# The remainder of a rounded weight: VectorE's subtraction, or an accumulating DMA

## The chip, the cores and the metric

The kernel runs on one core of a Trainium2 chip. The metric is the device time of one execution in microseconds: the median of 3 runs, 2380.43 us (2377.82 to 2381.09).

## The reference

One inference step of two layers of an encoder, in fp32, for 512 frames of a new stream and 32 frames of a running one (544 columns in all), model width 2048, 16 heads of 128. Layer 0 mixes by stick-breaking attention, layer 1 by a gated linear recurrence (HGRN2). Cut to what matters here:

```python
for layer in range(DEPTH):                              # 2
    hp = rms_norm(xp, norm_w[layer]); hs = rms_norm(xs, norm_w[layer])
    # qa, ka, va, g = split(h @ w_in[layer], 4): (544 x 2048) @ (2048 x 8192)
    op = mixer(hp) * silu(g)                            # attention or recurrence, by head
    xp = xp + op @ w_out[layer]                         # (544 x 2048) @ (2048 x 2048)
    xs = xs + osm @ w_out[layer]
```

The outputs are the two streams, the new keys and values of layer 0 and the states of layer 1.

## The kernel before

**Three products for one.** TensorE multiplies in the fp32r format. To keep fp32's precision, each factor is split: a rounded part (hi) and the remainder (lo = raw - hi). A product of weights and activations is then hi x hi + hi x lo + lo x hi (`part`, L467). The activations `act_hi` and `act_lo` (16 row tiles of 128 x 544) are split once per stage; the weights are split as they stream through.

**Halves.** The weights come in halves of 512 KB: eight row tiles of one tile of 128 output columns (128 partitions x 1024 elements). Two halves make an output tile. Halves are numbered by g through the whole kernel: per layer 16 heads x 8 halves (q, k, v and gate of one head, two each), and then 32 halves of `w_out`, in pairs of output tiles of 4 halves; 320 in all. Each of the three tensors `w_raw`, `w_hi`, `w_lo` has a ring of 4 slots (RING, L53); half g uses slot g mod 4. A half is 48 matmuls of 272 columns.

**The chain of a half, before.** SP loads `w_raw` (`half`, L314) when half g-4 of the slot has its remainder (`lo_ready`). ScalarE writes `w_hi` (`hi`, L786) when TensorE is through with half g-4 (`half_done`) and the load has landed. VectorE writes `w_lo` (`lo`, L1139) when `hi_ready` counts the half, and counts `lo_ready`. TensorE waits for `lo_ready` ahead of the half (`half_ready`, L478). In the loops ScalarE and VectorE prepare half g+AHEAD (L54: 3) at step g, that is before the other work of that step.

**The order of each engine is written by hand.** A head is eight steps u = 0 to 7 on every engine. TensorE does half u of the next head and then a piece of the mixer of this head (`mixer_stage`); ScalarE and VectorE do, in each step, first the split of a coming weight half, and then their piece of the mixer. The heads 0 to 14 are a hardware loop. The last head (`for u in range(-1, 7)`) has no next head; TensorE fills the time between its mixer pieces with the first products of the output stage, activation tile k by k, according to LAST_FILL (L77), and waits for the remainder of each activation tile (`act_lo_ready`). There the rounded activations are written by ScalarE in groups (LAST_SPLIT, L73), their remainders k = 0 to 2 and 15 by VectorE, and k = 3 to 14 by GpSimd, one after the other (`split_last`, L444). g0 is the first output half of the layer; the halves g0 to g0+3 belong to the first pair of output tiles.

**Output stage.** Pairs i = 0 to 7. When a tile of a pair is done, VectorE adds the old residual (L1533). In layer 0, ScalarE then scales the tile for the next layer, squares it and stores it (`out_tile`, L1091), and GpSimd adds up the squares (`add_squares`, L434); in layer 1 it is transposed by TensorE, copied by ScalarE and stored (`put_y`). SP loads the next old residuals when a tile has been written, ahead of the weights of the next pair.

**Start.** x is loaded in pieces, transposed, scaled, squared and split, tile by tile (k = 0 to 15), while the products of the first four halves start three tiles behind. START_SPLITS (L69) says after which k ScalarE and VectorE split the first halves. GpSimd makes constants until 13.5 us and then adds up squares.

Of the kernel before, what the change touches and what calls it, by code (L numbers as in the profile page):

```python
# [37 lines left out]
H = 16  # L38
# [15 lines left out]
AHEAD = 3  # L54
# [23 lines left out]
             {-1: [], 0: [], 1: range(0, 4), 2: [4, 5], 3: [6, 7, 8], 4: [9, 10], 5: [11, 12], 6: [13, 14]}]  # L78

# [26 lines left out]
def encoder_step(nc, x_prompt, x_sample, cache_k, cache_v, state_hgrn, norm_w, w_in, w_out, q_norm_w, k_norm_w,  # L106
# [4 lines left out]
    with ExitStack() as ctx:  # L111
# [12 lines left out]
        w_hi = sb("w_hi", [P, RING, KH, P], F32R)  # L124
        w_lo = sb("w_lo", [P, RING, KH, P], F32R)
# [121 lines left out]
        hi_ready = sem("hi_ready"); lo_ready = sem("lo_ready"); half_done = sem("half_done")  # L247
# [43 lines left out]

        def added(l, n):

            return n + (l * LAYER_TILES + 4 * H + 1)
# [94 lines left out]
        def _(pool):  # L389
# [63 lines left out]
            split_last(0)  # L453

            pool.wait_ge(o_ready, H)
            ch.done(pool.memset(sq_sum, 0.0))
            ch.wait()
            with pool.Fori(0, KT) as i:
                add_squares(i + KT, x_sq)
            split_last(1)  # L460

        @block.tensor
        def _(pe):
# [14 lines left out]
            def half_ready(g, t, kh):  # L478
                pe.wait_ge(lo_ready, g + 1)
# [3 lines left out]
            def half(g, slot, t, par, kh, wait_act=None):  # L483

                half_ready(g, t, kh)
# [218 lines left out]
            for k in range(KT + LAG):  # L704
                if k < KT:
                    start_turn(k)
                if k >= LAG:
                    f = k - LAG
                    for par in range(2):
                        if f % KH == 0:  # L710
                            half_ready(par + 2 * (f // KH), par, f // KH)
# [9 lines left out]
            for l in range(2):  # L721
# [20 lines left out]
                for u in range(-1, 7):  # L742
                    if u >= 0:
                        mixer_stage(l, H - 1, u)
                    for k in LAST_FILL[l][u]:
                        for par in range(2):
                            if k % KH == 0:
                                half_ready(g0 + par + 2 * (k // KH), t0 + par, k // KH)
# [30 lines left out]
        def _(act):  # L779
# [6 lines left out]
            def hi(g, slot):  # L786
# [7 lines left out]
            def raw_count(g, slot):  # L794
                if isinstance(g, int):
                    return 16 * (g // RING + 1)
                return (g - slot) * 4 + 16
# [207 lines left out]
            hi(6, 2)  # L1005
# [18 lines left out]
            for l in range(2):  # L1024
# [39 lines left out]
                for u in range(-1, 7):  # L1064
# [5 lines left out]
                    act_split(LAST_SPLIT[l][u])  # L1070
                    if u == 1:
# [492 lines left out]
```

## Time and profile before

| | |
|---|---|
| median of 3 runs | 2380.43 us |
| profiled execution: span from the first to the last instruction | 2378.9 us |
| TensorE, VectorE, ScalarE, GpSimd busy | 2339.8, 1252.8, 1016.0, 96.3 us |
| bytes moved by DMA | 211.29 MB, mean 89 GB/s |

The profile is of one execution, and its own time is the span and a little around it; the span lies within the scatter of the three runs, 1.5 us below their median. Busy time of TensorE is the time in which a matmul is in its pipeline, and counts waits between matmuls only when they are longer than that. In the rows, PE is TensorE, DVE VectorE, ACT ScalarE, POOL GpSimd, SP SyncE; a q behind a name is the engine's queue of DMA issues. The number behind an L is a line of the kernel. All of ScalarE's operations go through one helper and have its line, L784: they are told apart by what they write.

### The profile page before, as it was taken

How to read it: one execution, taken by the hardware profiler on the slowest of the kernel's cores; microseconds unless marked ns; L12 is line 12 of the kernel's file. 1: busy time of each engine (PE TensorE's matmuls, PEld its weight loads, DVE VectorE, ACT ScalarE, POOL GpSimd, SP SyncE). 2: the span in 40 equal slices, each digit the busy share in tenths (PEclk: the TensorE clock that was granted, in tenths of full speed). 3: DMA queues.
4: the chain of work that ended last, by engine and by line, in shares of the span. 5: the costliest groups of instructions: out<-in, count | busy, mean ns of one | idle time of the engine just before them, and what ended most of it. 6: DMA issues, size and time to landing. Idle time of an engine off the chain costs nothing. (4 is left out here: it accounts for less than half of the span.)

```text
span 2378.9 us, 46268 instructions
## 1 busy us (share of the span) xinstructions
PE 2339.8 (98%) x18457; PEld 2313.1 (97%) x18457; DVE 1252.8 (53%) x2277; ACT 1016.0 (43%) x1386; POOL 96.3 (4%) x95
## 2 busy tenths in 40 slices
PE   7999999999999999999999999999999999998999
PEld 6999999999999999899999999999999999997999
DVE  6444444444444444432457777777777777777221
ACT  5444444444444444532344444444444444444221
POOL 6000000000000000311100000000000000003000
PEclk9999999999999999999999999999999999998999
DMA  7333222222222332264532222222222222211542
GB/s 233 100 87 87 86 84 84 84 84 84 84 85 85 87 88 77 62 162 118 135 91 74 74 74 74 69 71 73 72 68 73 74 74 74 74 47 55 150 117 78
DMA packets 388088, 211.29 MB, mean 89 GB/s; under 512 B 9091, under 2 KB 378294, under 8 KB 388022
## 3 DMA queue, kind: packets, MB, share of 16 engines
q1 hardware_dynamic: 340182, 181.19, 26.8%
q10 hardware_dynamic: 47872, 29.64, 4.1%
q8 instruction: 22, 0.36, 0.1%
q14 instruction: 12, 0.10, 0.0%
HBM read 186.41 MB, written 24.38 MB: 89 GB/s over the span
## 5 line engine op out<-in xcount | busy, mean ns | idle before, releaser
L474 PE MATMUL psum<-act_hi,w_hi 128*128 128x272 f32 x5120 | 1081.0, 292 | 12.3 <-DVE act_lo L1151 4.0
L474 PE MATMUL psum<-act_hi,w_lo 128*128 128x272 f32 x5120 | 1062.6, 289 | 0.0
L474 PE MATMUL psum<-act_lo,w_hi 128*128 128x272 f32 x5120 | 1059.3, 288 | 0.0
L1142 DVE TENSOR_TENSOR w_lo<-w_raw,w_hi 128x1024 fp32r<-128x1024 f32 x320 | 400.7, 1252 | 858.3 <-ACT w_hi L784 858.1
L474 PEld LDWEIGHTS psum<-act_hi,w_hi 128*128 128x128 f32 x5120 | 805.3, 189 | 15.6 <-DVE w_lo L1142 4.1
L474 PEld LDWEIGHTS psum<-act_lo,w_hi 128*128 128x128 f32 x5120 | 807.7, 189 | 0.0
L474 PEld LDWEIGHTS psum<-act_hi,w_lo 128*128 128x128 f32 x5120 | 803.2, 190 | 0.0
L784 ACT ACTIVATE w_hi<-w_raw 128x1024 fp32r<-128x1024 f32 x320 | 338.0, 1057 | 683.9 <-PE psum L474 640.3
L784 ACT ACTIVATE work<-work 128x544 f32<-128x544 f32 (+2 forms) x368 | 261.3, 723 | 320.8 <-DVE work L1265 206.9
L784 ACT ACTIVATE work<-psum 128x512 f32<-128x512 f32 (+4 forms) x256 | 109.7, 483 | 149.4 <-PE psum L465 116.0
L450 POOL TENSOR_TENSOR act_lo<-full,act_hi 128x544 fp32r<-128x544 f32 x24 | 37.1, 1547 | 1910.8 <-DVE act_lo L1151 1882.5
L595 PE MATMUL psum<-work 128*128 128x64 f32 x768 | 100.0, 273 | 3.6 <-DVE work L1271 3.6
L595 PEld LDWEIGHTS psum<-work 128*128 128x128 f32 x768 | 94.5, 193 | 6.0 <-issue 2.3
L1159 DVE TENSOR_TENSOR Y<-psum,rstd_x 128x544 f32<-128x544 f32 x126 | 90.5, 718 | 8.7 <-ACT rstd_x L784 6.3
L784 ACT ACTIVATE work<-work,one_c 128x544 f32<-128x544 f32 (+1 forms) x80 | 78.2, 977 | 2.1
L1533 DVE TENSOR_TENSOR work<-psum,work 128x544 f32<-128x544 f32 x32 | 23.2, 724 | 92.6 <-PE psum L474 92.6
L784 ACT ACTIVATE work<-Y 128x1088 f32<-128x1088 f32 x64 | 56.3, 879 | 21.9 <-PE psum L577 21.9
L784 ACT ACTIVATE sp_hi<-work 128x1376 fp32r<-128x1376 f32 x32 | 43.4, 1356 | 48.1 <-DVE work L1195 46.7
L1284 DVE COPY_PREDICATED work<-level_mask,psum 128x64 f32<-128x64 int32 x384 | 61.1, 239 | 0.0
L465 PE MATMUL psum<-ident,work 128*128 128x128 f32 (+2 forms) x289 | 48.0, 274 | 7.0 <-DMA work<-in_hgrn_norm_w 3.7
L439 POOL TENSOR_TENSOR work<-work 128x544 f32<-128x544 f32 x32 | 47.1, 1473 | 169.8 <-ACT work L784 169.1
L1271 DVE TENSOR_TENSOR work<-work 128x272 f32<-128x272 f32 (+1 forms) x112 | 50.6, 452 | 0.0
(204 smaller groups left out, 1711.7 us busy)
## 6 DMA issues: line engine op xcount, KB each, us to landing
w_raw<-in_w_in SPq DMA_DIRECT2D x256, 512.0 KB, 4.0
w_raw<-in_w_out SPq DMA_DIRECT2D x64, 512.0 KB, 6.6
out<-work ACTq DMA_DIRECT2D x48, 256.0 KB, 2.4
x_residual<-work ACTq DMA_DIRECT2D x32, 272.0 KB, 3.8
work<-x_residual SPq DMA_DIRECT2D x32, 272.0 KB, 2.9
full<-in_x_prompt SPq DMA_DIRECT2D x3, 1024.0 KB, 11.2
work<-in_cache_k ACTq DMA_DIRECT2D x16, 128.0 KB, 2.2
work<-in_cache_v ACTq DMA_DIRECT2D x16, 128.0 KB, 4.0
```

The lines of the kernel that those rows point to most:

```text
L439: pool.tensor_tensor(sq_sum, sq_sum, squares, ALU.add).then_inc(x_summed, 1)
L450: pool.tensor_tensor(act_lo[:, k, :], full[:, k, :], act_hi[:, k, :].bitcast(F32), ALU.subtract).then_inc(act_lo_ready, 1)
L465: return pe.matmul(out, in_, ident[0:n, 0:n], is_transpose=True, start=True, stop=True, **kw)
L474: mm = pe.matmul(acc[par][:, j, :], w[:, slot, k % KH, :], a[:, k, j * HT:(j + 1) * HT], start=(k == 0 and n == 0), stop=(k == KT - 1 and ...
L595: mm = pe.matmul(M[bank][:, b * 64:(b + 1) * 64], x[:, b * P:(b + 1) * P], rhs, start=True, stop=True)
L784: return nc.scalar.activation(out, in_, f, **kw)
L1142: dve.tensor_tensor(w_lo[:, slot], w_raw[:, slot], w_hi[:, slot].bitcast(F32), ALU.subtract).then_inc(lo_ready, 1)
L1159: dve.tensor_tensor(Y[:, j, :].rearrange("p (a t) -> p a t", a=2), acc[j % 2], rstd_x[:].rearrange("p (a t) -> p a t", a=2), ALU.mult).the ...
L1271: dve.tensor_tensor(x2, cut(qs)[1], d2, ALU.mult).then_inc(r_x, 1)
L1284: ins = dve.copy_predicated(dst, msk, src)
L1533: dve.tensor_tensor(x_new[par].rearrange("p (a t) -> p a t", a=2), acc[par], x_old[par].rearrange("p (a t) -> p a t", a=2), ALU.add).then_ ...
```

## The change

The remainder is made in another place. ScalarE reads a raw half twice: it writes the negated rounded copy into `w_lo` and the rounded copy into `w_hi`. GpSimd then issues a DMA that adds `w_raw` to `w_lo` where it lies, so that `w_lo` = raw - hi. VectorE has no part in it any more. What goes with it:

- `lo_ready` becomes four semaphores `lo_added`, one per slot, that the DMA counts. SP's loads and TensorE's halves wait for them.
- AHEAD becomes 2.
- GpSimd has the issues of all 320 halves in its queue, between its other work: in the start loop ahead of `add_squares`, in the last heads between the subtractions of the activations (LAST_LO says ahead of which k), in the output stage of layer 0 between the sums of squares.
- In the last heads ScalarE splits half g0+2 after step u = 0; the out pairs split from pair 1 on.

```diff
-AHEAD = 3
+AHEAD = 2
+LAST_LO = [{3: 2, 4: 3, 12: 4}, {3: 2, 6: 3, 8: 4}]
...
@@ SP @@
-                    sp_eng.wait_ge(lo_ready, g - RING + 1)
+                    sp_eng.wait_ge(lo_added[slot], of_slot(g - RING, slot))
...
@@ GpSimd @@
-            for n in range(KT):
-                add_squares(n, (x_sq, x_sq_b)[n % 2])
+            def lo(g, slot):
+                pool.wait_ge(hi_ready, g + 1)
+                pool.sem_inc(lo_begun, 1)
+                pool.dma_start(w_lo[:, slot], w_raw[:, slot], accum_op=ALU.add).then_inc(lo_added[slot], 16)
+
+            for n in range(KT + 1):
+                if n in START_SPLITS:
+                    g = START_SPLITS.index(n)
+                    lo(g, g % RING)
+                if n < KT:
+                    add_squares(n, (x_sq, x_sq_b)[n % 2])
...
             def split_last(l):
                 base = (2 * l + 1) * KT
+                g0 = l * LAYER_HALVES + IN_HALVES
                 for k in range(DVE_SPLITS, KT - 1):
+                    if k in LAST_LO[l]:
+                        lo(g0 + LAST_LO[l][k], LAST_LO[l][k] % RING)
                     pool.wait_ge(act_hi_ready, base + k + 1)
                     pool.wait_ge(act_lo_ready, base + k)
...
+                lo(g0 + 5, 1)
...
+                    with pool.Fori(1, KT // 2) as i:
+                        for u in range(4):
+                            out_lo(l, i, u)
+                            if u >= 2:
+                                add_squares(i * 2 + (KT + u - 2), x_sq)
...
@@ TensorE @@
-            def half_ready(g, t, kh):
-                pe.wait_ge(lo_ready, g + 1)
+            def half_ready(g, slot, t, kh):
+                pe.wait_ge(lo_added[slot], of_slot(g, slot))
...
@@ ScalarE @@
-                act.wait_ge(raw_loaded[slot], raw_count(g, slot))
+                act.wait_ge(raw_loaded[slot], of_slot(g, slot))
+                func(w_lo[:, slot], w_raw[:, slot], ACT.Copy, scale=-1.0)
                 func(w_hi[:, slot], w_raw[:, slot], ACT.Copy).then_inc(hi_ready, 1)
...
-            hi(6, 2)
...
                     act_split(LAST_SPLIT[l][u])
+                    if u == 0:
+                        hi(g0 + 2, 2)
                     if u == 1:
                         hi(g0 + 3, 3)
...
-                        if not ((first and u < 3) or (last and l == 1 and u + AHEAD >= 4)):
+                        if not (first or (last and l == 1 and u + AHEAD >= 4)):
...
@@ VectorE @@
-            def lo(g, slot):
-                dve.wait_ge(hi_ready, g + 1)
-                dve.tensor_tensor(w_lo[:, slot], w_raw[:, slot], w_hi[:, slot].bitcast(F32), ALU.subtract
-                                  ).then_inc(lo_ready, 1)
```

(VectorE's calls of `lo` and `split_ahead` go as well.)

## Rows read from the trace of the kernel before

**Rows 1.** The page, busy us by engine, share of the span, instructions.
```profile
PE 2339.8 (98%) x18457; PEld 2313.1 (97%) x18457; DVE 1252.8 (53%) x2277; ACT 1016.0 (43%) x1386; POOL 96.3 (4%) x95
```

**Rows 2.** Windows: stretch, its length, busy us (instructions) by engine, clock, DMA share, GB/s.
```profile
0.00:26.00 26.00, 14.15 (x56) 11.33 (x57) 12.17 (x20) 11.40 (x19) 18.46 (x43) 1.00 0.90 293
...
110.00:950.00 840.00, 840.00 (x6603) 831.42 (x6602) 347.02 (x400) 371.00 (x454) 0.00 (x0) 1.00 0.30 85
...
1010.00:1182.00 172.00, 170.34 (x1358) 169.93 (x1358) 53.97 (x47) 51.48 (x65) 20.82 (x16) 1.00 0.54 143
...
1232.00:2125.00 893.00, 893.00 (x7193) 886.77 (x7192) 634.37 (x1517) 402.86 (x584) 0.00 (x0) 1.00 0.25 72
2125.00:2196.00 71.00, 59.62 (x423) 57.71 (x421) 51.35 (x109) 33.43 (x56) 17.93 (x12) 0.90 0.14 41
```

**Rows 3.** Waits of TensorE, longest first: releaser, us in total, times, longest.
```profile
PE psum L627 <- DVE own_lo L1332: 4.2, 1, 4.2
```

**Rows 4.** Groups of instructions: busy us, mean ns of one, idle before, releaser.
```profile
L1142 DVE TENSOR_TENSOR w_lo<-w_raw,w_hi 128x1024 fp32r<-128x1024 f32 x320 | 400.7, 1252 | 858.3 <-ACT w_hi L784 858.1
L784 ACT ACTIVATE w_hi<-w_raw 128x1024 fp32r<-128x1024 f32 x320 | 338.0, 1057 | 683.9 <-PE psum L474 640.3
```

**Rows 5.** DMA: a queue's packets, MB, share; issues with KB and us to landing.
```profile
q1 hardware_dynamic: 340182, 181.19, 26.8%
...
w_raw<-in_w_in SPq DMA_DIRECT2D x256, 512.0 KB, 4.0
w_raw<-in_w_out SPq DMA_DIRECT2D x64, 512.0 KB, 6.6
...
full<-in_x_prompt SPq DMA_DIRECT2D x3, 1024.0 KB, 11.2
```

**Rows 6.** Timeline (start us, us, what), a head of layer 1: ScalarE, then TensorE.
```profile
1598.21 1.04 ACT L784 ACTIVATE w_hi<-w_raw 128x1024 fp32r<-128x1024 f32 x1
...
1609.95 0.50 PE L474 MATMUL psum<-act_hi,w_hi 128*128 128x272 f32 x2
```

**Rows 7.** Timeline of the start: GpSimd, ScalarE, TensorE.
```profile
13.45 4.61 POOL L439 TENSOR_TENSOR work<-work 128x544 f32<-128x544 f32 x3
13.53 1.05 ACT L784 ACTIVATE w_hi<-w_raw 128x1024 fp32r<-128x1024 f32 x1
...
19.19 0.82 PE L474 MATMUL psum<-act_hi,w_hi 128*128 128x272 f32 x2 [3.79 <-DVE w_lo L1142]
```

**Rows 8.** Timeline, last head of layer 0: ScalarE, GpSimd, TensorE.
```profile
976.56 0.73 ACT L784 ACTIVATE work<-work,one_c 128x544 f32<-128x544 f32 x1
...
980.34 13.11 POOL L450 TENSOR_TENSOR act_lo<-full,act_hi 128x544 fp32r<-128x544 f32 x8 [6.93 <-ACT act_hi L784]
...
984.01 1.04 ACT L784 ACTIVATE w_hi<-w_raw 128x1024 fp32r<-128x1024 f32 x1
...
995.42 0.33 PE L465 MATMUL psum<-ident,work 128*128 128x128 f32 x1 [1.66 <-DVE sp_lo L1200]
```

**Rows 9.** Timeline of ScalarE, entry of layer 1.
```profile
1189.07 1.99 ACT L784 ACTIVATE w_hi<-w_raw 128x1024 fp32r<-128x1024 f32 x2
1194.46 1.06 ACT L784 ACTIVATE w_hi<-w_raw 128x1024 fp32r<-128x1024 f32 x1 [3.40 <-PE psum L474]
```

**Rows 10.** Timeline, last head of layer 1: VectorE, ScalarE, TensorE.
```profile
2152.45 1.60 DVE L1271 TENSOR_TENSOR work<-work 128x272 f32<-128x272 f32 x1
...
2172.35 1.06 ACT L784 ACTIVATE w_hi<-w_raw 128x1024 fp32r<-128x1024 f32 x1 [3.90 <-PE psum L474]
...
2176.13 1.08 PE L595 MATMUL psum<-work 128*128 128x64 f32 x8 [1.56 <-DVE work L1271]
...
2182.34 1.93 DVE L1142 TENSOR_TENSOR w_lo<-w_raw,w_hi 128x1024 fp32r<-128x1024 f32 x1 [2.06 <-ACT w_hi L784]
```

**Rows 11.** Timeline, one pair of layer 0's output stage: VectorE, ScalarE.
```profile
1059.00 0.72 DVE L1533 TENSOR_TENSOR work<-psum,work 128x544 f32<-128x544 f32 x1 [1.02 <-PE psum L474]
...
1061.16 1.05 ACT L784 ACTIVATE w_hi<-w_raw 128x1024 fp32r<-128x1024 f32 x1
```

More of the change, by code:

```diff
@@ L246, in encoder_step @@
         raw_loaded = [sem(f"raw_loaded{i}") for i in range(RING)]
-        hi_ready = sem("hi_ready"); lo_ready = sem("lo_ready"); half_done = sem("half_done")
+        hi_ready = sem("hi_ready"); lo_begun = sem("lo_begun"); lo_added = [sem(f"lo_added{i}") for i in range(RING)]; half_done = sem("half_done")
         evacuated = sem("evacuated")
@@ L290, in encoder_step, with of_slot @@
         NL = len(LEVELS)
+        def of_slot(g, slot):
+            if isinstance(g, int):
+                return 16 * (g // RING + 1)
+            return (g - slot) * 4 + 16
         def added(l, n):
@@ L451, in split_last, with in_lo, out_lo @@
                                        ).then_inc(act_lo_ready, 1)
[L453 to L460, printed above, removed]
+                lo(g0 + 5, 1)
+            def in_lo(l, h, u):
+                lo(h * HEAD_HALVES + (l * LAYER_HALVES + u + AHEAD), (u + AHEAD) % RING)
+            def out_lo(l, i, u):
+                lo(i * 4 + (l * LAYER_HALVES + IN_HALVES + u + AHEAD), (u + AHEAD) % RING)
+            for l in range(2):
+                for u in range(0 if l else 4, HEAD_HALVES):
+                    in_lo(l, 0, u)
+                with pool.Fori(1, H) as h:
+                    for u in range(HEAD_HALVES):
+                        in_lo(l, h, u)
+                split_last(l)
+                if l == 0:
+                    pool.wait_ge(o_ready, H)
+                    ch.done(pool.memset(sq_sum, 0.0))
+                    ch.wait()
+                    for par in range(2):
+                        add_squares(par + KT, x_sq)
+                    with pool.Fori(1, KT // 2) as i:
[3 more added lines that the diff above has]
+                                add_squares(i * 2 + (KT + u - 2), x_sq)
+                else:
+                    with pool.Fori(1, KT // 2 - 1) as i:
+                        for u in range(4):
+                            out_lo(l, i, u)
+                    for u in range(4 - AHEAD):
+                        out_lo(l, KT // 2 - 1, u)
         @block.tensor
@@ L483, in half @@
             def half(g, slot, t, par, kh, wait_act=None):
-                half_ready(g, t, kh)
+                half_ready(g, slot, t, kh)
                 part(slot, par, range(kh * KH, (kh + 1) * KH), wait_act).then_inc(half_done, 1)
@@ L710, in _ @@
                         if f % KH == 0:
-                            half_ready(par + 2 * (f // KH), par, f // KH)
+                            half_ready(par + 2 * (f // KH), par + 2 * (f // KH), par, f // KH)
                         mm = part(par + 2 * (f // KH), par, [f], 0)
@@ L747, in _ @@
                             if k % KH == 0:
-                                half_ready(g0 + par + 2 * (k // KH), t0 + par, k // KH)
+                                half_ready(g0 + par + 2 * (k // KH), par + 2 * (k // KH), t0 + par, k // KH)
                             mm = part(par + 2 * (k // KH), par, [k], w0)
@@ L789, in hi @@
                     act.wait_ge(half_done, g - RING + 1)
-                act.wait_ge(raw_loaded[slot], raw_count(g, slot))
+                act.wait_ge(raw_loaded[slot], of_slot(g, slot))
+                func(w_lo[:, slot], w_raw[:, slot], ACT.Copy, scale=-1.0)
                 func(w_hi[:, slot], w_raw[:, slot], ACT.Copy).then_inc(hi_ready, 1)
[L794 to L797, printed above, removed]
             def split_ahead(l, h, u):
@@ L1463, in _ @@
                 for u in range(0 if l else 4, HEAD_HALVES):
-                    split_ahead(l, 0, u)
                     if u == 2:
@@ L1476, in _ @@
                     for u in range(HEAD_HALVES):
-                        split_ahead(l, h + 1, u)
                         if l == 1 and u == 6:
@@ L1517, in out_pair @@
                     for par in range(2):
-                        for u in ((0, 1, 2), (3,))[par]:
-                            if (first and u < 3) or (last and l == 1 and u + AHEAD >= 4):
-                                continue
-                            lo(i * 4 + (l * LAYER_HALVES + IN_HALVES + u + AHEAD), (u + AHEAD) % RING)
                         dve.wait_ge(half_done, i * 4 + (l * LAYER_HALVES + IN_HALVES + par + 3))
```

12 lines of the change are left out of this document (removed).

## The prediction

> **What bounds the kernel now.** I read the busy times first: TensorE is busy for 98% of the span, VectorE for 53%, ScalarE for 43%, GpSimd for 4% [rows 1]. A matrix engine that is busy for the whole time bounds the kernel only if it does not wait, so the second view is the busy time by stage. In the two head loops TensorE is busy for the whole of the stretch, 840.00 of 840.00 us in layer 0 and 893.00 of 893.00 us in layer 1 [rows 2]. No VectorE work can be worth anything there, although VectorE is busy for 71% of the loop of layer 1. TensorE's gaps lie outside: at the start (14.15 busy of 26), in the last head of layer 0 and of layer 1 (59.62 busy of 71 in the latter, at a granted clock of 0.90). The third view is the list of what TensorE waits for: it has thirteen entries, and the longest is 4.2 us in all, on a remainder of the scores that VectorE makes late [rows 3]. The 400.7 us that leave VectorE [rows 4] are therefore hidden under TensorE, and what decides is whether the new way of making the remainder is late for TensorE.
>
> **The change, part by part.** Call a half late if its remainder lands after TensorE could start on it. Before, the chain for a half was: load, ScalarE 1.06 us, VectorE 1.25 us [rows 4]. Now it is: load, ScalarE twice 1.06 us, GpSimd issues, the accumulating transfer lands. Let L be the time from the end of ScalarE's second write to the landing, the issue on GpSimd included.
>
> *L.* No row of before shows an accumulating DMA, nor any DMA from GpSimd. Bounds from the nearest rows: a plain load of the same 512 KB lands after 4.0 us; a load of 1024 KB, as many bytes as this one has to read, after 11.2 us in the crowded start [rows 5]. In between: SP's queue moved 181.19 MB in 26.8% of the span, 284 GB/s, so 1.85 us of the 4.0 is moving and 2.15 is fixed. With two operands to read, the moving counts twice: 2.15 + 3.70 = 5.85, and about 0.65 for the issue and for GpSimd's semaphore. I take 6.5 us as estimate, 4.0 and 11.2 as ends.
>
> By the Trainium skill, "DMA: Bandwidth & Descriptors" (section Anatomy of one DMA — SWDGE (gpsimd) path), a DMA from GpSimd takes about 2.0 us plus its bytes over 436 GB/s, and by "Collectives: The Full Stack" (The bandwidth ceiling) the adding itself is free but there are two source reads. That would make L 2.0 + 2 x 1.2 = 4.4 us, and the sum below about 10 us instead of 20. No run here shows either yet.
>
> *Head loops.* The look-ahead falls from three halves to two, but ScalarE no longer stops for the half before. In layer 1 the tightest step is the one at the top of a head: ScalarE gets to it at 1598.21, would end its two writes at 1600.3, and TensorE wants that half at 1609.95 [rows 6]: 9.6 us. The other steps of both loops have 11 us or more by the same count. With 6.5 us the loops stay at nothing. If L passes 9.6, that cover is gone and layer 1 pays the excess once per head, 15 times. VectorE's 1.25 us per half are worth nothing there, ScalarE's 1.06 us cost nothing, since it waited 683.9 us ahead of its 320 roundings [rows 4]. SP's next load of a slot now waits for the landing: behind it in SP's queue stand the loads of the next halves and of the residual, and these have about two halves to spare.
>
> *Start.* GpSimd now does add_squares(0), issue 0, add_squares(1), issue 1 in this order. ScalarE's second rounding, which started at 13.53, starts 1.05 later and ends at 16.7; GpSimd's two sums (1.54 each, 4.61 for three from 13.45 on [rows 7]) and its first issue end at about 16.9. So the second remainder lands at 16.9 + L. TensorE, which waited for it until 19.19 before, is busy from then on nearly without a gap, so the delay goes straight to the end. The DMA engines are busy for 90% of this stretch [rows 2], so I take L = 7.5 here: 24.4 - 19.2 = **+5.2**; ends +1.7 (L = 4.0) and +8.9.
>
> *Last head of layer 0.* GpSimd's queue now holds LAST_LO's issues between the subtractions of the activations. The one for half g0+2 stands ahead of k=3 and waits for ScalarE's rounding at u = 0, and behind it stand all of k=3 to 14, for which TensorE waits k by k. ScalarE ends head 15's first step at 977.3 and the two writes at 979.4; TensorE has k=3 at about 981.8, and head 15's scores, which stand behind it, start at 983.3. Then k=4 waits for the rounding of g0+3, which comes after all eight activation roundings: it started at 984.01 and now runs 984.9 to 987.0. GpSimd starts k=4 at about 988.0 rather than 980.34, at 13.11/8 = 1.64 us each [rows 8]; k=10 is ready at 999.5, TensorE is through it at 1001.0, where it started the next product (cumulated scores) at 995.42: **+5.6**. Everything after that shifts with it. With GpSimd at 1.36 us each it would be +4; if an issue holds GpSimd for 1.5 us rather than 1, +6.6. Nothing excludes either.
>
> *Entry of layer 1.* The rounding of the third half used to be done in the last pair of layer 0; now it comes after fourteen activation roundings. The two writes stand where two others stood, 1189.07 to 1191.06, and TensorE wants the half when the second one is done, 1194.46 [rows 9]. 1191.06 + 6.5 - 1194.46 = **+3.1**; ends +0.5 and +7.8.
>
> *Last head of layer 1.* Two effects. GpSimd's k=8 waits for the rounding of g0+4, which starts only when TensorE has finished half g0, 2172.35 (2.1 for the writes, 1.0 for the issue, 1.4 for the subtraction): TensorE gets k=8 at 2177 and, with 1.5 us of products, comes 2.4 us late to the score product that it started at 2176.13. Against that, VectorE's 1.93 us remainder at 2182.34, ahead of a chain that TensorE waits for, goes away, about 1.6 net [rows 10]: **+0.8**, ends -4 and +3.
>
> *Output stages.* A pair of output tiles is 24 us long. In layer 0 the half that TensorE wants at the middle of the pair is rounded after both tiles of the pair before have been written: ScalarE starts at 1061.16, ends its two writes at 1063.3. The pair began at 1059.0, so the third half is due at 1071.0 [rows 11]: 7.7 us, in 7 pairs; layer 1 has 6 places of the same tightness. Here the DMA engines are busy for 54% [rows 2] and loads land after 6.6 us rather than 4.0 [rows 5]. L = 6.5 costs nothing, L = 9.1 costs 13 x 1.4 = 18. Some of those 2.6 us are loads queued behind each other, which this transfer does not share; I take **+5**, ends 0 and 13 x 3.5 = 45.
>
> Sum: 5.2 + 5.6 + 3.1 + 0.8 + 5 = 19.7 us. The profiled span is 2378.9, which makes 2398.6; the median of the runs lies 1.5 above that span, so the time to be measured is **2400 us**.
>
> **Rivals.** (a) *The transfer is slow.* For: in TensorE's terms it reads twice and writes once 320 times, and the output stages already keep the DMA engines half busy. Against: 9.6 us is well above two plain loads' moving time. At L = 11: start 8.7, layer 0 5.6, entry 7.5, layer 1's last head 2, output 13 x 3.3 = 43, layer 1's loop 15 x 1.4 = 21: 88 us, 2468. A rule of the Trainium skill points this way, "SBUF — State Buffer" (SBUF: two separate sides, and Who interferes with whom): a DMA issued by GpSimd needs GpSimd to write descriptors, and VectorE's fp32 copies and scalar operations between SBUF tiles lock it out. The rows show a lock of that sort between the two engines only for arithmetic: a 272-column product of VectorE takes 1.60 us beside GpSimd's subtractions [rows 10].
>
> (b) *Faster, by the last head of layer 1.* There VectorE's products run at 1.08 to 1.60 us beside GpSimd's subtractions, and TensorE waits 4.2 us for what comes of it [rows 3, 10]. If the issues spread the subtractions so that they miss these products, the 11.4 us of TensorE's idle time in this stretch [rows 2] come back. That outweighs the rest only if L is below about 4, so that start and entry cost 1 us or less: -11.4 + 5.6 + 1 = -4.8, 2375.6. The subtractions still fall on these products in my count, which speaks against it.
>
> (c) *No change to be measured.* L of 4 and GpSimd's subtractions at 1.36: 1.7 + 4 + 0.5 - 3 = 3, 2383. For: 4.0 is what a plain load of these bytes takes. Against: the order of GpSimd's queue alone costs 4 or more.
>
> **How the numbers follow.** Forecast 0.68, (a) 0.17, (b) 0.05, (c) 0.10. The forecast's own range is 2388 (L = 4.5) to 2420 (L = 9). The range is 2386 to 2440: about 0.08 lie below, (b) and most of (c), and 0.12 above, most of (a). A change of 0.2%, 4.8 us, is about what can be told from none. Faster by more than that: (b) at its best, 0.04. Within: (c) and the rest of (b), 0.10. Slower: 0.86.
>
> **What would show it.** TensorE's list of waits should have the accumulating transfer as releaser at the start (about 5 us), at the third half of layer 1 (3 us) and perhaps in the output stages, and GpSimd's subtraction of the activations in the last head of layer 0 (with the cumulated product of head 15 some 5.6 us later after the loop's end than before). The head loops should still show TensorE busy for the whole stretch. ScalarE should have 640 weight roundings of 1.06 us. VectorE's share should fall by 17 points. The prediction is wrong if the landing takes over 9.6 us (waits inside the loop of layer 1), or if TensorE's scores of head 15 start no later relative to the loop's end than before.

## The result

The changed kernel takes **2406.39 us** (median of 4 runs, 2403.85 to 2407.41), the kernel before beside it 2380.6 us: a ratio of 1.0107, 95% interval 1.0095 to 1.0119. It is slower by 26 us, where 19.6 us were forecast. The profiled execution has a span of 2404.1 us, against 2378.9 before: 25.2 us to explain.

The page of the kernel after, busy us by engine, share of the span, instructions:

```profile
PE 2346.2 (98%) x18457; PEld 2318.1 (96%) x18457; DVE 877.1 (36%) x1957; ACT 1296.4 (54%) x1706; POOL 366.2 (15%) x415
```

VectorE has 16 points less (52.7% to 36.5%), ScalarE 11 more, GpSimd 11 more [rows 1]. TensorE does the same matmuls in 6 us more, and the other 19 us are gaps. The windows of after (stretch, its length, busy us and instructions of TensorE, its weight loads, VectorE, ScalarE and GpSimd, clock, DMA share, GB/s) tell the stages apart:

```profile
0.00:26.00 26.00, 7.40 (x27) 5.15 (x27) 9.34 (x14) 11.37 (x17) 17.43 (x44) 1.00 0.91 271
...
110.00:960.00 850.00, 850.00 (x6683) 841.29 (x6683) 218.42 (x288) 471.64 (x574) 99.63 (x116) 1.00 0.72 157
981.00:1024.00 43.00, 35.90 (x257) 34.40 (x255) 16.19 (x20) 31.32 (x46) 21.58 (x17) 0.92 0.48 118
1024.00:1200.00 176.00, 171.75 (x1356) 170.23 (x1356) 12.48 (x19) 74.89 (x89) 44.67 (x43) 1.00 0.91 216
...
1255.00:2148.00 893.00, 893.00 (x7193) 886.78 (x7192) 499.06 (x1397) 508.22 (x702) 101.83 (x117) 1.00 0.62 142
```

Against [rows 2]: the two head loops are as full as before. The DMA share has risen from 0.30 to 0.72 in the loop of layer 0, from 0.25 to 0.62 in that of layer 1, from 0.54 to 0.91 in the output stage of layer 0. TensorE's waits in the kernel after (releaser, us in total, times, longest) are led by the new transfer and by GpSimd's subtractions, which had 0.9 us before; the longest entry before was 4.2 us, for VectorE's work on the scores [rows 3]:

```profile
PE psum L519 <- DMA w_lo<-w_raw: 16.6, 8, 8.1
PE psum L519 <- POOL act_lo L472: 10.7, 2, 6.4
...
PE psum L672 <- DVE own_lo L1365: 1.8, 1, 1.8
```

The groups of after (busy us, mean ns of one, idle before) and the DMA page (a queue's packets, MB and share of the 16 engines; issues with KB and us to landing) give the price of the new operations:

```profile
L454 POOL DMA_DIRECT2D w_lo<-w_raw x320 | 277.0, 866 | 1902.4 <-ACT w_hi L829 1849.1
...
L829 ACT ACTIVATE w_lo<-w_raw 128x1024 fp32r<-128x1024 f32 x320 | 335.8, 1049 | 109.4 <-PE psum L519 65.0
L829 ACT ACTIVATE w_hi<-w_raw 128x1024 fp32r<-128x1024 f32 x320 | 334.1, 1044 | 0.0
```

```profile
q0 software_dynamic: 46080, 167.79, 38.6%
q1 hardware_dynamic: 340182, 181.19, 26.3%
...
w_lo<-w_raw POOLq DMA_DIRECT2D x320, 512.0 KB, 5.2
...
full<-in_x_prompt SPq DMA_DIRECT2D x3, 1024.0 KB, 16.3
```

The queue of GpSimd's transfers takes 38.6% of all 16 engines for fewer bytes than the loads, which take 26.3%. The loads of x, which share the engines with the first transfers, land after 16.3 us instead of 11.2 [rows 5].

**Where the 25.2 us lie.** To compare stretches I took the start of the same matmul in each profile. The first and the last of a group stand in its row; these are, in before, the products that sum the squares of q and k in layer 0 (two per head, 32 in all), and in after the same and those that sum the squares of `o` in layer 1 (line, engine, products, duration in ns, first and last start in us):

```profile
L501 PE MATMUL psum<-qk_hi,ones_r x32: 393/394/396, 85.4 to 969.5; 128*128 128x512 f32 x32
```

```profile
L546 PE MATMUL psum<-qk_hi,ones_r x32: 393/394/396, 96.5 to 980.6; 128*128 128x512 f32 x32
...
L704 PE MATMUL psum<-o_hi,ones_r x16: 393/393/501, 1308.4 to 2214.0; 128*128 128x512 f32 x16
```

From the first to the last of the 32 it is 884.1 us in both: that loop costs nothing. Cut at six such products, every profile of this study comes out like this, in us. "Start" ends with the first of the 32, "loop 0" with the last; "last head 0" with the last attention product of head 15; "output, entry" with the sum of squares of x ahead of layer 1; "layer 1" with the state update product of its last head; "last head 1" with the last sum of `o`. What is left behind it is 190.1 or 190.2 us everywhere.

| | start | loop 0 | last head 0 | output, entry | layer 1 | last head 1 | span |
|---|---|---|---|---|---|---|---|
| before | 85.4 | 884.1 | 36.4 | 194.8 | 956.0 | 32.0 | 2378.9 |
| after | 96.5 | 884.1 | 40.9 | 202.2 | 956.0 | 34.3 | 2404.1 |
| e1_start_vec | 85.3 | 884.1 | 41.0 | 200.2 | 957.0 | 35.2 | 2392.9 |
| e2_no_dma | 79.3 | 884.1 | 40.9 | 194.7 | 955.9 | 32.0 | 2377.0 |
| e3_order | 96.5 | 884.0 | 37.9 | 200.3 | 956.9 | 27.1 | 2392.8 |
| e4_out_early | 98.9 | 884.1 | 40.9 | 194.9 | 956.0 | 34.4 | 2399.3 |
| e5_start_early | 94.7 | 884.1 | 40.9 | 199.5 | 956.8 | 32.2 | 2398.3 |
| e6_copy | 90.5 | 884.0 | 41.8 | 195.2 | 955.9 | 34.1 | 2391.6 |
| e7_twice | 82.7 | 884.1 | 36.5 | 194.8 | 956.3 | 35.4 | 2379.9 |
| e8_no_sub | 75.6 | 884.1 | 35.4 | 194.8 | 952.9 | 27.0 | 2359.9 |
| e9_all | 85.7 | 884.1 | 38.6 | 194.8 | 956.0 | 26.4 | 2375.7 |
| e10_all_later | 85.3 | 884.1 | 37.5 | 195.0 | 956.0 | 26.2 | 2374.2 |

After against before: +11.1, 0, +4.5, +7.4, 0, +2.3. A stretch that an edit doesn't touch moves by up to 2.7 us from profile to profile: the start is 96.5 in after and 98.9 in e4_out_early, output and entry are 202.2 in after and 199.5 in e5_start_early, the last head of layer 1 is 34.3 in after, 32.2 in e5_start_early and 35.2 in e1_start_vec. A difference of that size in one of these cells, the +2.3 too, is not shown to be an effect. Only the last head of layer 0 holds within 0.1 (40.9 or 41.0).

**What the clock adds.** A part of this, of the loss and of the scatter, is TensorE's granted clock, which has two levels here, 2.4 GHz (1.00) and 1.2 GHz (0.50). Its mean over the span is 0.996 in before, 0.993 in after and 0.999 in e8_no_sub. As a share of the span 9.5, 16.8 and 2.4 us were not granted. An estimate from these is that the clock costs after up to 7 us more than before, and the 6 us more of busy time fit that. The last head of layer 1, cut as in the table, in before and then in after (clock third from the end):

```profile
2156.70:2188.70 32.00, 23.28 (x174) 22.47 (x173) 22.24 (x58) 10.76 (x17) 10.28 (x8) 0.95 0.31 88
```

```profile
2179.70:2214.00 34.30, 27.35 (x174) 26.53 (x173) 20.44 (x50) 11.58 (x18) 13.63 (x11) 0.80 0.54 128
```

The same 174 matmuls are busy for 4.1 us longer at the lower clock, while TensorE's idle time there is 1.8 us less. "Output, entry" was granted 0.99 in after and 1.00 in e1_start_vec, e3_order and e5_start_early, with the same longest wait of 1.8 us, and took 1.9 to 2.7 us less there.

The start of after in the timeline (start us, us, what, and in brackets the idle time before it with its releaser), TensorE and then GpSimd:

```profile
22.66 0.82 PE L519 MATMUL psum<-act_hi,w_hi 128*128 128x272 f32 x2 [8.06 <-DMA w_lo<-w_raw]
...
26.45 0.82 PE L519 MATMUL psum<-act_hi,w_hi 128*128 128x272 f32 x2 [2.06 <-DMA w_lo<-w_raw]
...
52.50 0.52 PE L519 MATMUL psum<-act_hi,w_hi 128*128 128x272 f32 x2 [2.19 <-DMA w_lo<-w_raw]
```

```profile
13.48 0.98 POOL L454 DMA_DIRECT2D w_lo<-w_raw  x1
14.22 1.61 POOL L449 TENSOR_TENSOR work<-work 128x544 f32<-128x544 f32 x1
16.98 0.88 POOL L454 DMA_DIRECT2D w_lo<-w_raw  x1 [1.15 <-ACT w_hi L829]
```

The second half's products start at 26.45 where they started at 19.19 [rows 7]: 7.26 us. Then a third wait, for the fourth half, at 52.50. The waits for the subtractions of x, up to the first sums product, in before and in after:

```profile
PE psum L474 <- DVE act_lo L1425: 3.3, 2, 2.5
```

```profile
PE psum L519 <- DVE act_lo L1458: 4.8, 3, 2.5
```

The last head of layer 0, TensorE and GpSimd:

```profile
993.16 0.82 PE L519 MATMUL psum<-act_hi,w_hi 128*128 128x272 f32 x2 [6.43 <-POOL act_lo L472]
```

```profile
990.88 0.86 POOL L454 DMA_DIRECT2D w_lo<-w_raw  x1 [21.59 <-ACT w_hi L829]
991.44 1.66 POOL L472 TENSOR_TENSOR act_lo<-full,act_hi 128x544 fp32r<-128x544 f32 x1
998.11 0.88 POOL L454 DMA_DIRECT2D w_lo<-w_raw  x1 [5.00 <-ACT w_hi L829]
998.72 13.35 POOL L472 TENSOR_TENSOR act_lo<-full,act_hi 128x544 fp32r<-128x544 f32 x8
```

GpSimd stands at the issue for ScalarE's copy, and the subtraction of k = 3 stands behind it; before, eight subtractions ran from 980.34 on without a stop [rows 8]. In layer 1 the same thing happens at k = 8, GpSimd and TensorE:

```profile
2195.55 0.87 POOL L454 DMA_DIRECT2D w_lo<-w_raw  x1 [13.56 <-ACT w_hi L829]
```

```profile
2197.94 0.79 PE L519 MATMUL psum<-act_hi,w_hi 128*128 128x272 f32 x2 [4.25 <-POOL act_lo L472]
```

Last, a pair of layer 0's output stage and the entry of layer 1:

```profile
1063.17 0.52 PE L519 MATMUL psum<-act_hi,w_hi 128*128 128x272 f32 x2 [0.79 <-DMA w_lo<-w_raw]
...
1215.64 0.52 PE L519 MATMUL psum<-act_hi,w_hi 128*128 128x272 f32 x2 [1.84 <-DMA w_lo<-w_raw]
```

### The profile page after: what moved, and what is told of

It reads as the page before. It is cut to its first block and busy times, and to the rows that moved or that the text cites. A ratio compares the mean times of both kernels' runs of the same rounds, so it can differ in the third digit from the quotient of the medians.

```text
span 2404.1 us, 46598 instructions
## 1 busy us (share of the span) xinstructions
PE 2346.2 (98%) x18457; PEld 2318.1 (96%) x18457; DVE 877.1 (36%) x1957; ACT 1296.4 (54%) x1706; POOL 366.2 (15%) x415
## 3 DMA queue, kind: packets, MB, share of 16 engines
q0 software_dynamic: 46080, 167.79, 38.6%
q1 hardware_dynamic: 340182, 181.19, 26.3%
## 5 line engine op out<-in xcount | busy, mean ns | idle before, releaser
L519 PE MATMUL psum<-act_hi,w_hi 128*128 128x272 f32 x5120 | 1082.9, 293 | 38.6 <-DMA w_lo<-w_raw 16.6
L454 POOL DMA_DIRECT2D w_lo<-w_raw x320 | 277.0, 866 | 1902.4 <-ACT w_hi L829 1849.1
L829 ACT ACTIVATE w_lo<-w_raw 128x1024 fp32r<-128x1024 f32 x320 | 335.8, 1049 | 109.4 <-PE psum L519 65.0
L640 PEld LDWEIGHTS psum<-work 128*128 128x128 f32 x768 | 94.7, 193 | 3.2 <-issue 1.3
L829 ACT ACTIVATE work<-psum,eps 128x1024 f32<-128x1024 f32 (+1 forms) x64 | 34.5, 589 | 61.0 <-PE psum L510 59.2
L1228 DVE SCALAR_TENSOR_TENSOR work<-psum,work 128x512 f32<-128x512 f32 (+2 forms) x48 | 27.5, 629 | 101.0 <-ACT work L829 101.0
L829 ACT ACTIVATE full<-work,vecs 128x544 f32 (+1 forms) x16 | 12.0, 749 | 85.6 <-DVE work L1549 85.6
## 6 DMA issues: line engine op xcount, KB each, us to landing
full<-in_x_prompt SPq DMA_DIRECT2D x3, 1024.0 KB, 16.3
```

What stands on the lines that cost most here:

```text
L454: pool.dma_start(w_lo[:, slot], w_raw[:, slot], accum_op=ALU.add).then_inc(lo_added[slot], 16)
L519: mm = pe.matmul(acc[par][:, j, :], w[:, slot, k % KH, :], a[:, k, j * HT:(j + 1) * HT], start=(k == 0 and n == 0), stop=(k == KT - 1 and ...
L640: mm = pe.matmul(M[bank][:, b * 64:(b + 1) * 64], x[:, b * P:(b + 1) * P], rhs, start=True, stop=True)
L829: return nc.scalar.activation(out, in_, f, **kw)
L1228: ins = dve.scalar_tensor_tensor(out=za[:, at:at + n], in0=src, scalar=0.0, in1=za[:, at:at + n], op0=ALU.max, op1=ALU.add)
```

## The experiments

Three losses (start; the last heads; output stage and entry) with two suspected causes, the landing of the transfer and the order on GpSimd, and a gain that can't be seen in the time, VectorE's. e1, e3 and e4 take one loss away each, the others price the parts.

**e1_start_vec.** VectorE makes the first four remainders, behind its subtraction of x's tile k = 1, 2, 6, 8; ScalarE and GpSimd leave these four out:

```diff
+                if k in START_SPLITS and START_SPLITS.index(k) < RING:
+                    g = START_SPLITS.index(k)
+                    dve.wait_ge(hi_ready, g + 1)
+                    dve.tensor_tensor(w_lo[:, g], w_raw[:, g], w_hi[:, g].bitcast(F32), ALU.subtract
+                                      ).then_inc(lo_first, 1)
```

> The kernel after, but the remainders of the first four halves (g = 0 to 3) are made by VectorE's subtraction again; all later ones by the accumulating transfer. Theory (the start is lost to the landing of the first transfers, which queue behind the loads of weights and x): the first sums product of PE comes back from 96.5 us to about 85.5, the time falls by 11 us, from 2406.4 to about 2395.5. Rival 1 (the start is lost to ScalarE's doubled writes, or to something that all later halves do too): the gain is at most 2 us, 2404 or more. Rival 2 (the transfers of halves 4 and 5, which remain, hold PE instead): half the gain, about 2401.

Measured: 2393.64 us (ratio to before 1.0052, 1.0038 to 1.0065), 12.8 us less than after; the first sums product at 85.3. The start is lost to the first four transfers, all of it; rivals 1 and 2 fall. The loads and ScalarE's work of the other 316 halves are as in after.

**e2_no_dma.** No transfer: GpSimd counts the semaphore itself. The addition is left out, and so the remainder.

```diff
-                pool.dma_start(w_lo[:, slot], w_raw[:, slot], accum_op=ALU.add).then_inc(lo_added[slot], 16)
+                pool.sem_inc(lo_added[slot], 16)
```

> The kernel after without the accumulating transfers: GpSimd raises their semaphore at once, so the addition of the weights is left out and the remainder tile holds the negated rounded copy. ScalarE's second writes, the waits and the order on GpSimd stay. Theory (all of the loss is the time from ScalarE's write to the landing, and the traffic of the landing): 25 us fall away, about 2380, within 3 us of the kernel before; VectorE's relief is then worth next to nothing. Rival 1 (ScalarE's second write costs too): 2385 to 2392. Rival 2 (VectorE's relief is worth something that the landing hides): below 2377.

Measured: 2378.22 us (0.9989, 0.998 to 0.9998): 28.2 us fall away, a little more than expected. The table shows what lies under the sum. Output and entry are back at 194.7. The start is not at 85.4 but at 79.3, of which the clock can have 1.7 (1.00 granted against 0.98 in before): there VectorE's relief is worth something that the landing hid, so rival 2 is right in that stretch. And the last head of layer 0 stays at 40.9, exactly as in after, with no transfer in the kernel. Its loss is therefore not the transfer but the order on GpSimd, together with the two writes on ScalarE that the order waits for: TensorE waits three times for GpSimd's subtractions in that stretch, and GpSimd's row shows why (it waits for ScalarE's rounded half, then runs eleven subtractions):

```profile
PE psum L519 <- POOL act_lo L472: 7.0, 3, 5.3
```

```profile
980.64 17.54 POOL L472 TENSOR_TENSOR act_lo<-full,act_hi 128x544 fp32r<-128x544 f32 x11 [5.89 <-ACT w_hi L829]
```

**e3_order.** The issues in the last heads go behind later evictions:

```diff
-LAST_LO = [{3: 2, 4: 3, 12: 4}, {3: 2, 6: 3, 8: 4}]
+LAST_LO = [{4: 2, 7: 3, 12: 4}, {6: 2, 8: 3}]
...
+                if l == 1:
+                    lo(g0 + 4, 0)
                 lo(g0 + 5, 1)
```

> The kernel after with the issues of the transfers in the last heads moved on GpSimd: behind the evictions k = 4, 7, 12 in place of 3, 4, 12 (layer 0) and behind k = 6 and 8 and the end of the head in place of 3, 6, 8 (layer 1), so that no eviction of the head waits behind a transfer whose copy ScalarE has not yet written. Theory (the holds of GpSimd are the whole loss of the two last heads): the waits of PE of 6.4 and 4.25 us for GpSimd's activation parts go, the stretches fall from 42.2 to about 37.8 us and from 64.0 to 62 us or less, the time by 4.5 + 2, to about 2400. Rival (the later issue makes the halves late for the output stage or the first heads behind it): the same time moves into waits for the remainder's DMA, 2404 to 2410.

Measured: 2394.51 us (1.0061, 1.0047 to 1.0075), 11.9 us less than after, nearly twice the expectation. Layer 0's last head gives 3.0 of the 4.5 us; layer 1's gives 7.2 instead of 2 (6.3 with the 0.9 that the stretch ahead of it is longer), and at 27.1 us it lies 4.9 below before, although the granted clock was 0.85 there and 0.95 in before. VectorE's relief shows in it: e8_no_sub, which takes the subtraction away and leaves GpSimd's order as before, comes to 27.0 too. The wait of 4.2 us for `own_lo` [rows 3] is gone from this stretch's list of waits (after 2160 us, to the end of the head), whole:

```profile
PE psum L666 <- ACT work L831: 2.9, 1, 2.9
PE psum L706 <- DVE o_lo L1411: 1.9, 1, 1.9
PE psum L521 <- DVE act_lo L1186: 1.1, 1, 1.1
PE psum L642 <- DVE work L1306: 1.1, 1, 1.1
```

The kernel after had spent that gain on GpSimd's wait for ScalarE. The rival falls: the later transfers hold TensorE 0.56 us once in these heads. Of layer 0's stretch 1.5 us stay above before; TensorE still waits 3.1 us there for GpSimd.

**e4_out_early.** In layer 0's output stage the half that is due at the middle of the next pair is rounded and sent ahead of the second output tile and its squares; in the last pair this is layer 1's third half:

```diff
+                        if l == 0 and u == 3:
+                            hi(i * 4 + (l * LAYER_HALVES + IN_HALVES + 4 + AHEAD), AHEAD % RING)
                         if l == 0 and u >= 2:
                             out_tile(i, u - 2, last)
```

> The kernel after with one half in four of layer 0's output stage rounded and sent off earlier on ScalarE and GpSimd: half 4i+6 ahead of the second output tile and its squares of pair i, not behind them (in the last pair it is the first half of layer 1's first split). Theory (the +3.8 us of layer 0's output stage and the +3.6 us of layer 1's entry are late landings of just this half): PE's waits of 0.3 to 0.8 us for the remainder's DMA in every pair and of 1.84 us at the entry go, the time falls by 3.8 + 3.6, to about 2399. Rival 1 (the stage is lost to DMA traffic, 0.91 of the engines busy): no more than 1.5 us. Rival 2 (ScalarE's eviction, now later by two writes of 1.05 us, holds PE): the time rises by up to 2 us a pair, to 2420.

Measured: 2400.95 us (1.0082, 1.0068 to 1.0095), 5.4 us less. The stretch has 194.9 us, 7.3 less than after and the 194.8 of before (in this profile the start, which the edit does not touch, is 2.4 us longer, at a granted clock of 0.95 against 0.98). The transfer's line in the stretch's waits in after, and the whole list in e4_out_early:

```profile
PE psum L519 <- DMA w_lo<-w_raw: 4.3, 5, 1.8
```

```profile
PE psum L523 <- DVE act_lo L1191: 3.6, 3, 1.6
```

Both rivals fall: the DMA share is no lower (0.94 over the output stage) and the landing there no faster (7.2 us in the median), so the traffic alone costs nothing, and ScalarE has room. It was the one late half per pair.

**e5_start_early.** `START_SPLITS = [1, 2, 4, 6, 12, 14]` in place of `[1, 2, 6, 8, 14, 16]`.

> The kernel after with the third to sixth of the start's splits placed at k = 4, 6, 12, 14 instead of 6, 8, 14, 16, so that their transfers are issued about 2 us of ScalarE and VectorE work sooner. Theory (of the start's 11 us, 3.9 us come from the half g = 3, rounded 42 us into the run and landed at 52.4, which is only issued too late): PE's wait of 2.19 us at 52.50 and what follows go, the first sums product comes at about 93 instead of 96.5 us, the time falls by 2 to 4, to 2402 to 2404. Rival (the DMA engines are full, so an earlier issue lands no earlier, or pushes back x): within 1.5 us of the kernel after, or up to 3 us slower.

Measured: 2402.32 us (1.0099, 1.0083 to 1.0114), 4.1 us less, at the edge of the theory's range. But the profile has only 1.8 of it in the start, within the scatter of that stretch, and the rest in stretches that the edit doesn't touch; TensorE still waits 10.7 us for two remainders there (12.3 for three in after). That the fourth half is merely issued too late is not settled by it.

**e6_copy.** The same transfer without the adding; the remainder is left out.

```diff
-                pool.dma_start(w_lo[:, slot], w_raw[:, slot], accum_op=ALU.add).then_inc(lo_added[slot], 16)
+                pool.dma_start(w_lo[:, slot], w_raw[:, slot]).then_inc(lo_added[slot], 16)
```

> The kernel after with GpSimd's transfer as a plain copy of the weights over the remainder tile, without adding (the remainder is left out); everything else, the 512 KB of each transfer too, stays. Theory A (the adding makes the landing slow: 2.87 us of all 16 engines for 512 KB against 1.85 for a load from memory): the landing falls by about 1 us in the median, from 5.2 to about 4.2, and in the crowded start from 9.3 to about 7, the time by 4 to 10, to 2396 to 2402. Rival (what costs is the issue by GpSimd and the way from one on-chip tile to another, whether adding or not): landing within 0.3 us, time within 2 us of the kernel after.

Measured: 2392.08 us (1.0053, 1.0038 to 1.0069), 14.3 us less. The queue and the issues of this kernel:

```profile
q0 software_dynamic: 46080, 167.79, 21.0%
...
w_lo<-w_raw POOLq DMA_DIRECT2D x320, 512.0 KB, 3.1
```

The landing falls from 5.2 to 3.1 us in the median (at the start 9.3 to 7.7, in the loop of layer 1 4.8 to 3.1, in layer 0's output stage 6.6 to 4.1), twice what theory A said, and the rival falls. With the same packets and bytes the adding takes 0.386 x 2404.1 = 928 us of all 16 engines in place of 0.210 x 2391.6 = 502: a factor of 1.85. The Trainium skill, "Collectives: The Full Stack" (The bandwidth ceiling), says of a collective's reduction that the add itself costs nothing but needs two source reads through one ring, and so halves the throughput (its ratio there: 1.93); the 1.85 here agrees, but that the second read is the cause no run here shows. Nearly the whole of "output, entry" (-7.0) and 6.0 us of the start hang on the adding.

**e7_twice.** The kernel before, with ScalarE's second write added:

```diff
+                func(w_lo[:, slot], w_raw[:, slot], ACT.Copy, scale=-1.0)
                 func(w_hi[:, slot], w_raw[:, slot], ACT.Copy).then_inc(hi_ready, 1)
```

> The kernel before, with ScalarE's second, negated write of the rounded weights added into the remainder tile ahead of VectorE's subtraction, which then overwrites it: ScalarE's doubled time alone, without the transfers and without VectorE's relief. Theory (ScalarE has room nearly everywhere; the copy of 1.05 us delays VectorE's subtraction only in the start and at the last heads): 0 to +3 us on the kernel before, 2380 to 2383. Rival (the doubled writes are a good part of the loss): +8 or more.

Measured: 2382.22 us (1.0012, 1.0003 to 1.0021): +1.9 us on before's 2380.28 for 336 us of work on ScalarE, as expected. The cells don't say where: the last head of layer 1 has 3.4 us more, at a granted clock of 0.81 against 0.95, and the start 2.7 less, at 1.00 against 0.98.

**e8_no_sub.** The kernel before without VectorE's subtraction; TensorE's third product reads `w_hi` and the remainder is left out. TensorE's halves and SP's next loads wait for `hi_ready` instead of `lo_ready`, so the chain of a half is shorter by the subtraction as well.

```diff
-                dve.wait_ge(hi_ready, g + 1)
-                dve.tensor_tensor(w_lo[:, slot], w_raw[:, slot], w_hi[:, slot].bitcast(F32), ALU.subtract
-                                  ).then_inc(lo_ready, 1)
+                pass
```

> The kernel before with VectorE's subtraction taken out and nothing in its place; TensorE's third product reads the rounded weights twice, so that the remainder is left out. It shows what VectorE's 400 us of relief are worth at most. Theory (VectorE's subtraction is on PE's path in two places only: in the start, where the kernel after without its transfers reached the first sums product at 79.3 us against 85.4, and in the last head of layer 1, 27.1 us against 32.0 with the better order): -6 - 5 = -11, about 2369.5. Rival (the relief is worth nothing): within 2 us of 2380.5. Rival (VectorE's subtraction also sets the head loops): below 2350.

Measured: 2363.12 us (0.9937, 0.9923 to 0.995), 17 us faster than before, half as much again as expected. The two places are right (start -9.8, last head of layer 1 -5.0), with 1.0 in layer 0's last head and 3.1 just ahead of layer 1's. These 3.1 are the clock; the last 17 us of that stretch, in before and then in e8_no_sub:

```profile
2140.00:2157.00 17.00, 14.49 (x91) 13.78 (x91) 15.76 (x33) 12.12 (x22) 7.70 (x5) 0.80 0.00 1
```

```profile
2126.00:2143.00 17.00, 14.82 (x116) 13.97 (x114) 15.61 (x34) 12.13 (x22) 6.09 (x4) 1.00 0.02 5
```

A fifth of 17 us is 3.4. Over the whole kernel TensorE's waits add up to 34.4 us in before and 23.6 here, 10.8 of the 19.0 by which this span is shorter; the mean clock, 0.996 against 0.999, makes 7 of the rest by the estimate above. The loop of layer 0 has 884.1 us here too. So of 400.7 us of VectorE's work about 11 held TensorE, some 7 came back with the clock, and the rest was hidden.

**The three edits together.** e9_all joins e1_start_vec, e3_order and e4_out_early; e10_all_later also has `{4: 2, 9: 3, 13: 4}` for layer 0.

> The kernel after with the three edits together: VectorE makes the remainders of the first four halves, the transfers in the two last heads are issued behind later evictions, and one half in four of layer 0's output stage goes earlier. Theory (the three losses lie in different stretches and add): by the stretches that the single edits left (start 85.3, head loop 884.1, last head of layer 0 37.9, its output and the entry 194.9, layer 1 to its last head 956.5, last head 27.1, rest 190.1) a span of 2376 against 2378.9 before, a median near 2377.5, that is 1 to 5 us faster than the kernel before. Rival (with the start 11 us sooner, or the transfers placed closer together, they collide elsewhere): 2382 or more.

> The same three edits, but in layer 0's last head the second and third transfer are issued behind the evictions k = 9 and 13 in place of 7 and 12, since with 7 GpSimd still stood 1.82 us waiting for ScalarE's copy there and PE 2.31 us for GpSimd. Theory: the hold goes and the stretch falls from 37.9 towards 36.4, 1 to 1.5 us faster than the other kernel of this pair. Rival (the half then lands later by as much: PE waits for the DMA instead, 0.56 us there now): no difference, or 1 to 2 us slower.

Measured: e9_all 2376.23 us (0.9981, 0.9972 to 0.999), 30 us below after and 4 below before, as the stretches said: the losses add. It beats both kernels, by 0.2%. e10_all_later has 2377.86 us (0.9992, 0.9983 to 1.0001). Its stretch is 1.1 us shorter than that of e9_all, at a granted clock of 1.00 against 0.96, but its median is not lower and the two intervals overlap, so no difference is shown. TensorE's waits in its last head of layer 0 have only changed their name, as the rival said, from 3.1 us for GpSimd to:

```profile
PE psum L529 <- DMA w_lo<-w_raw: 3.4, 1, 3.4
...
PE psum L529 <- POOL act_lo L476: 0.8, 1, 0.8
```

## Why the prediction was right, and where its terms were off

**The bound and the head loops: right.** TensorE is at 850.00 of 850 and 893.00 of 893 us in the loops, and e8_no_sub shows from the other side that VectorE's work is worth nothing in layer 0's.

**L: 6.5 us taken, about 5.8 found** (0.6 us from ScalarE's end to the issue, 5.2 to the landing), with a spread by stage: medians of 4.8 in the loop of layer 1, 5.1 in that of layer 0, 6.6 in layer 0's output stage, 9.3 for the first two at the start. The smallest landing anywhere is 4.5. By the fit of the Trainium skill, "DMA: Bandwidth & Descriptors" (Anatomy of one DMA — SWDGE (gpsimd) path), the sum would have been about 10 us. Its L of 4.4 is met nowhere here, the smallest landing with the 0.6 ahead of it being 5.1, and 25.2 us were lost.

**Start: +5.2 forecast, +11.1 measured. This is the term of the sum that was mis-sized.** The issue came when the prediction said (16.98 for 16.9), but TensorE could start on the half only 9.5 us later, not 7.5: +7.26 on the second half. The upper end of 11.2, a load of 1024 KB in this stretch, was the nearer row. The other 3.9 us are in no step of the prediction. It took TensorE for busy from there on "nearly without a gap"; in fact the fourth half is late too, 2.19 us at 52.50, and the waits for the subtractions of x rise by 1.5 us (its loads land after 16.3 us instead of 11.2). e1_start_vec gives all of it back. How the 3.9 us divide between a late issue and full engines stays open (e5_start_early).

**Last head of layer 0: +5.6 forecast, +4.5 measured, for the reason given**: k = 3 and then k = 4 stand on GpSimd behind an issue that waits for ScalarE. e2_no_dma shows that it is the order and not the transfer. The sign that the prediction named is there: the scores of head 15 start 15.4 us after the last of the 32 products that end the loop, where they started 8.6 after it, and the cumulated product comes 30.5 after it, where it was 26.0. But where TensorE stands is not where the prediction had it: it waits once, 6.43 us for k = 3, and k = 4 to 10, on which the prediction's sum rests, come just in time. The first product of these scores, in before and in after:

```profile
978.03 0.50 PE L520 MATMUL psum<-qk_hi 128*128 128x512 f32 x1 [0.92 <-DVE qk_lo L1180]
```

```profile
996.05 0.63 PE L565 MATMUL psum<-qk_hi 128*128 128x512 f32 x1
```

**Entry +3.1, output stages +5: measured 3.6 and 3.8**, which are the 7.4 of the table, divided at the first product of layer 1. The place was right, the half that is rounded behind both output tiles. But all 3.8 us are in layer 0; layer 1's output stage costs nothing. And of the entry's 3.6 only 1.84 are the wait, where the prediction had 3.1; most of the rest is the clock, which had no term in the sum.

**Last head of layer 1: +0.8 forecast, +2.3 measured**, which is within the scatter of this cell (32.2 to 35.2 in kernels with the same code there). Both effects are there: a hold of 4.25 us at k = 8, and less waiting for VectorE (1.8 for `own_lo` instead of 4.2). Both were larger than the forecast's +2.4 and -1.6: e3_order, where the hold went, is 7.2 us below after (a part of it by the clock, 0.85 against 0.80) and 4.9 below before. That the net came out near the forecast is luck, two terms too small that cancel.

**The rivals.** (a), a transfer of 11 us, fell: the landing is 5.2 in the median. Nor is a lock of GpSimd's issue by VectorE seen: the 320 issues take 859 ns in the median and 979 at most. Only 20 of them run beside a scalar operation of VectorE between on-chip tiles; these take 874 to 979 ns, and in each of them VectorE's operation starts behind the issue. The Trainium skill's rule ("SBUF — State Buffer", Who interferes with whom) that VectorE's copies starve the writing of descriptors is thus not met here, and not put to the test either. (b) named a gain that exists, in its place, but it is 4.9 us with the better order (5.6 in e9_all) and not 11.4, and GpSimd's hold at k = 8 covers it in the kernel after. Its reason, subtractions spread so that they miss VectorE's products, is not the one: in e8_no_sub, with before's order on GpSimd, products of 272 columns still take 1.57 to 1.59 us beside them, and the stretch has 27.0 us all the same. (c) fell with GpSimd's order alone, 4.5 us.

**The account by parts**, from medians, each with the clock that goes with it: VectorE's subtraction gone -17.2 (e8_no_sub against 2380.28), ScalarE's second write +1.9 (e7_twice), the order on GpSimd, the shorter look-ahead and how these meet the second write +13.2 (what is left to e2_no_dma), a transfer of any kind +13.9 (to e6_copy), the adding +14.3 (to after): +26.1. The third of these is only what remains, not a measurement of its own.

## What to carry to other kernels

Work that is taken off a hidden engine gains only in the few places where that engine ends last, 17 of 400 us here; the replacement pays its latency in the places with the least slack. Look for those first: the first halves of a kernel, the transitions between stages, the one item per round that is issued last. An engine's queue that runs in order must not hold an issue that waits for a third engine ahead of work that someone waits for; moving the issues of the two last heads, three of which had done that, was worth 11.9 us. A wait of the bounding engine can cost more than its length by the clock that falls behind it, so the granted clock is to be read before a difference of a few us is put down to an edit. And here a hybrid was the answer: the new way where there is slack, the old one where there is none (e9_all, 0.2% below before).

## What the runs showed of the hardware

- A DMA that adds 512 KB from one on-chip tile to another takes 928/320 = 2.9 us of all 16 DMA engines, a plain copy of the same 502/320 = 1.57; a load of 512 KB took 1.85 by the rate of SP's queue [rows 5]. Landings: 5.2, 3.1 and 4.3 us in the median (the last for `w_in` in after).
- An issue of it stands on GpSimd for 0.86 us in the adding form and 0.53 us as a copy (medians), but GpSimd's next operation starts about 0.6 us (990.88 to 991.44) and 0.54 us after its start.
- A gap costs more than its length where TensorE's clock falls behind it. At the entry of layer 1 the wait is 1.84 us, and pairs of products that take 0.41 us take 0.66 us from 1217.01 to 1220.18 (granted clock 0.50, its lower level of 1.2 GHz, from 1217.0 to 1220.4, and 1.00 in the same stretch before); the whole comes to 3.6 us. It does not always fall: behind the same wait of 1.8 us it stayed at 1.00 in e1, e3 and e5.
